# Capping a row gather at five rows in flight, in a two-block network kernel

### What is the reference?

```python
e = (i1 * PEER_NKEYS + i2).reshape(TOK_BLOCK, PEER_HEADS * K)      # 256 tokens x 128 picks
gate = jax.nn.softmax(best_s, axis=-1).reshape(TOK_BLOCK, PEER_HEADS * K)
u = expert_u[e]
act = jax.nn.gelu(jnp.einsum('td,ted->te', xb, u), approximate=False)
coef = (gate * act.astype(jnp.float32)).astype(xb.dtype)
return jnp.einsum('te,ted->td', coef, expert_v[e])
```

### What does the change do?

Before GpSimd issues row n (n of 5 and more), it waits until row n-5 has landed in its buffer. All other waits stay as they are, and so do the order of the rows and the buffers.

```diff
+IN_FLIGHT = 5
...
                 j, before = gather_row(b, which, r)
+                if ROW[b, which, r] >= IN_FLIGHT:
+                    landed, times = SLOT_AT[ROW[b, which, r] - IN_FLIGHT]
+                    pool.wait_ge(row_loaded[landed], 16 * (times + 1))
                 if ROW[b, which, r] in not_ahead_of:
                     wait_group(pool, not_ahead_of[ROW[b, which, r]])
                 if before:
```

### What did one profiled run look like?

How to read it: one execution, slowest core, us unless ns; L and a number is a source line. 1 busy time by engine, 2 the same in 40 slices (tenths; PEclk the granted TensorE clock), 3 DMA queues, 4 the chain that set the end, 5 groups by cost and what they waited for, 6 DMA issues and landing times.

```text
span 1551.2 us, 22197 instructions
## 1 busy us (share of the span) xinstructions
PE 1356.4 (87%) x8206; PEld 964.0 (62%) x8206; DVE 1044.2 (67%) x2068; ACT 548.9 (35%) x1048; POOL 535.6 (35%) x620
## 2 busy tenths in 40 slices
PE   8999999997999999999999977777777787777775
PEld 7988998897899889878888863222222232222221
DVE  5666774579777456987776799575757576664445
ACT  6656664457566444422244123030303030202010
POOL 8300000000000000000000367777777777777771
PEclk9999999998999999999999988999999999999998
DMA  8454656543666554321245699999999999999996
GB/s 253 147 164 140 186 190 204 190 136 109 190 190 199 194 190 136 108 85 57 74 143 179 220 382 416 416 416 414 415 415 416 415 414 416 416 416 414 416 416 246
DMA packets 184014, 408.93 MB, mean 264 GB/s; under 512 B 10674, under 2 KB 91868, under 8 KB 183916
## 3 DMA queue, kind: packets, MB, share of 16 engines
q0 software_dynamic: 74096, 269.52, 43.2%
q1 hardware_dynamic: 109516, 137.06, 27.4%
q10 hardware_dynamic: 304, 1.05, 0.2%
HBM read 406.54 MB, written 1.05 MB: 263 GB/s over the span
## 4 chain that ended last, share of the span: by engine, by line
PE 49%; POOL 28%; issue 10%; DVE 8%; DMA 3%; ACT 1%; DVEq 0%; POOLq 0%; ACTq 0%
POOL arena L914 12%; PE banks L2254 11%; PE banks L2255 11%; PE banks L2256 11%; POOL wring L914 9%; POOL h_raw L914 4%; PE banks L2733 4%; PE banks L2498 3%; POOL sq L914 2%; PE banks L2595 2%; PE banks L2489 1%; DVE w_a_low L1412 1%; DMA wring<-in_expert_v_dram,eidx 1%; DMA arena<-in_expert_v_dram,eidx 1%; DVE h_raw L1660 1%
## 5 line engine op out<-in xcount | busy, mean ns | idle before, releaser
L914 POOL DMA_INDIRECT arena<-in_expert_u_dram,eidx x117 | 111.6, 954 | 674.0 <-DVEq L2073 636.1
L1412 DVE TENSOR_TENSOR w_a_low<-wring,w_a_high 128x1024 fp32r<-128x1024 f32 x192 | 236.2, 1233 | 121.4 <-ACT w_a_high L957 116.6
L2770 PE MATMUL banks<-arena 128*128 128x512 f32 x416 | 202.8, 614 | 59.5 <-DMA arena<-in_expert_v_dram,eidx 53.0
L957 ACT ACTIVATE w_a_high<-wring 128x1024 fp32r<-128x1024 f32 x192 | 201.1, 1052 | 123.7 <-PE banks L2256 120.8
L2254 PE MATMUL banks<-h_high,w_a_high 128*128 128x256 f32 (+1 forms) x832 | 238.1, 286 | 0.9 <-DVE h_low L1434 0.6
L2255 PE MATMUL banks<-h_low,w_a_high 128*128 128x256 f32 (+1 forms) x832 | 235.0, 282 | 0.0
L2256 PE MATMUL banks<-h_high,w_a_low 128*128 128x256 f32 (+1 forms) x832 | 233.5, 281 | 0.0
L2089 DVE CUSTOM_DVE_ANT_0 arena<-arena,banks 128x1024 f32<-128x1024 f32 x117 | 141.7, 1219 | 88.6 <-DMA arena<-in_expert_u_dram,eidx 87.5
L2770 PEld LDWEIGHTS banks<-arena 128*128 128x128 f32 x416 | 72.6, 192 | 190.1 <-issue 168.5
L2770 PE MATMUL banks<-wring,arena 128*128 128x512 f32 x308 | 148.6, 608 | 44.7 <-DMA wring<-in_expert_v_dram,eidx 38.7
L2254 PEld LDWEIGHTS banks<-h_high,w_a_high 128*128 128x128 f32 x832 | 156.2, 188 | 2.9 <-issue 1.3
(11 more groups left out here) (404 smaller groups left out, 2408.9 us busy)
## 6 DMA issues: line engine op xcount, KB each, us to landing
wring<-in_mlp_w_dram SPq DMA_DIRECT2D x64, 1024.0 KB, 5.3
wring<-in_w_in_dram SPq DMA_DIRECT2D x19, 1024.0 KB, 5.1
wring<-in_sb_w_qkv_dram SPq DMA_DIRECT2D x11, 1024.0 KB, 7.7
wring<-in_rg_w_in_dram SPq DMA_DIRECT2D x8, 1024.0 KB, 5.3
wring<-in_w_q_dram SPq DMA_DIRECT2D x8, 1024.0 KB, 5.4
wring<-in_sb_w_o_dram SPq DMA_DIRECT2D x4, 1024.0 KB, 5.0
wring<-in_rg_w_o_dram SPq DMA_DIRECT2D x4, 1024.0 KB, 5.0
wring<-in_w_o_dram SPq DMA_DIRECT2D x4, 1024.0 KB, 6.4
```

What stands on the lines that cost most here:

```text
L914: g.indirect_dma_start(out=grow(j), out_offset=None, in_=(expert_u, expert_v)[which][0], in_offset=bass.IndirectOffsetOnAxis(ap=eidx[:, tt ...
L957: a.activation(unit(n, 0), raw_unit(n), ACT.Copy).then_inc(w_high, 1)
L1412: v.tensor_tensor(unit(n, 1), raw_unit(n), unit(n, 0).bitcast(F32), ALU.subtract).then_inc(w_split, 1)
L2770: last = mm(y_banks[tt][half][:, :], diag[n % DIAGS], grow(j)[:, 512 * half:512 * (half + 1)], start=False, stop=True, skip_group_check=True)
```

### What were the times without the change?

| | |
|---|---|
| time, median of 3 runs | 1553.03 us (1551.53 to 1555.63) |
| the profiled execution, time | 1552.93 us |
| the profiled execution, span of the core | 1551.2 us |
| GpSimd issues the first row, the last row | 872.69 us, 1520.72 us |
| busy: TensorE, VectorE, ScalarE, GpSimd | 87%, 67%, 35%, 35% |
| moved by the software DMA queue (the gather) | 269.52 MB |
| mean DMA rate over the span | 264 GB/s |

### Faster or slower?

The edit cost 0.99% of the run time.

| | before | after |
|---|---|---|
| time, median of 6 runs | 1553.76 us (1551.53 to 1556.87) | 1569.38 us (1567.44 to 1571.7) |
| the profiled execution, time | 1552.93 us | 1573.46 us |
| the profiled execution, span | 1551.2 us | 1571.7 us |

The ratio is 1.0099, 95% interval 1.0084 to 1.0113: the kernel is slower by 1.0%, or 15.6 us.

What follows compares the result with a forecast made beforehand. The gather was taken as bound by DMA, 1.28 us a row; five rows cover 6.4 us against a 4.9 us round trip, so engines stay saturated. Nothing removed, nothing added: 1554 us, range 1549 to 1590.

Steps and rivals of the forecast that it cites:

- likeliest case: Whole kernel: time stays within 0.3% at 1554 us, nothing removed from the path and nothing added; chance 0.58.
- slower case: Gather under load: a row's own latency nearer 6.6 us, 6.9 us by five, 47 us more, 1600 us; slower chance 0.34.
- the lead buys nothing: Gather: DMA rate is the same at landing times of 9.6 and 20.3 us, so rows beyond those feeding the engines buy nothing.
- the added wait is hidden: GpSimd's issue of rows: the wait instruction costs nothing, since row 40 has two waits and still a 0.30 us gap.
- the start of the gather does not matter: Gather's start, sharing engines with the projection's loads: a queue of five still has something to send at every moment.
- The round trip of 4.9 us: Gather rows: 4.6 us to land from an almost empty queue plus about 0.3 us after release, leaving 1.5 us of slack.

### Why was the prediction right in its range and wrong in its likeliest case?

The prediction gave 1554 us, with a range of 1549 to 1590 and chances of 0.58 for no change and 0.34 for slower. The kernel took 1569.38 us against 1553.76, ratio 1.0099 (1.0084 to 1.0113). The range held it, the likeliest case did not happen. The sum behind the forecast had no term for the 15.6 us; the range held them because it was left wide for the slower case.

**The main cause.** With five rows in flight the round trip of a row just fits and has nothing to spare. From row 40 to the last a row landed every 1.3089 us and not every 1.2786, which is 14.3 us. Under a steady flow a row takes 6.0 us to land, and a blocked GpSimd starts the next one 0.26 us after the release: 6.3 us, and five rows at the 1.26 us between undisturbed landings last 6.3 us. An interruption of GpSimd or of a single row then leaves the DMA engines with too little to do, and it is not made up. The depth is shown as the cause by runs that change nothing else. With the same wait and another cap the kernel took 2220 us (2 rows), 1690.7 (4), 1569.4 (5), 1557.2 (6), 1555.6 (8) and 1555.9 (20), beside 1554 to 1555 with no cap.

**That the lead buys nothing: right for most of it.** The prediction said that the DMA rate is the same whether a row lands 10 or 20 us after its issue, so that rows beyond those needed to feed the engines are worth nothing. The cap of 8 cut the time to landing from 13.6 to 9.3 us (medians of 1000 to 1500 us), and the time stayed within the measurement (1.0006, 0.9996 to 1.0015).

**That the added wait is hidden: right.** It was read from a row with two waits and an unchanged gap of 0.30 us. With the wait in place before every row from row 20 on, but a cap that never binds, the kernel took 1555.86 us, ratio 1.0005 (0.9996 to 1.0015).

**That the start of the gather does not matter: right within 2 to 3 us.** With the cap from row 40 on only, the kernel took 1569.32 us (ratio 1.0096, 1.008 to 1.0113), all of the loss within the measurement.

**The round trip of 4.9 us: the term that was mis-sized.** It was 4.6 us, from a row issued when the queue was almost empty, plus 0.3 us from a release to the start of the next row. Five rows at 1.28 us last 6.4 us, so the prediction had 6.4 - 4.9 = 1.5 us in hand. Measured round trips are 5.2 us with two rows in flight (2 x 2.5975) and 6.2 us with four (4 x 1.550), while the engines moved only 339 GB/s; with five it is 6.0 + 0.3 us. So at five rows almost nothing was in hand. With a sixth row, 1.28 us more, the kernel took 1557.15 us. The Trainium skill, "DMA: Bandwidth & Descriptors", section "Anatomy of one DMA — SWDGE (gpsimd) path", gives about 2.0 us plus the bytes over 436 GB/s for one DMA of GpSimd, which for 512 KB is an estimate of 3.2 us, or 4.1 us with the 0.94 us of the instruction before it. The first row of the gather agrees with the second figure (4.2 us), but the rows in the stream took 5.9 to 6.0 us, so that sum is for a DMA by itself.

**The interruptions were left out of the sum.** The prediction worked with means per row. In the trace of before GpSimd, which runs ahead, is never seen to stop; once it has to wait for rows, it stops at eleven fixed rows for 0.69 to 1.69 us where 0.26 us is usual. About 8.7 of the 14.3 us that the landings from row 40 to row 511 lost lie right behind these stops, which is a reading of the traces (no run took the stops out); the other 5.6 us lie at late rows, longer instructions of GpSimd and small gaps, and were not told apart.

**The slower case had the right mechanism and the wrong form.** It priced a longer round trip (6.9 us by five, 1.38 us a row, 1600 us) as a uniform slowdown. The undisturbed steps did not grow like that: the median step between landings went from 1.265 to 1.273 us only, and a row took 6.0 us to land and not 6.6. Of the 14.3 us, 11.1 come from landings over 1.5 us after the one before, of which there were 32 and not 10.

### What carries over to other kernels?

Price a cap on transfers in flight by the round trip in the stream, not by that of a transfer that found the queue empty, and want a good interruption's worth on top: here 5 rows just covered the round trip and lost 1.0%, 6 lost 0.15%, and with 8 no loss could be measured. Between "just covers" and "one fewer" lies a cliff (1569 to 1691 us), so a cap is to be tried on both sides. The profile of an engine that runs ahead does not show how it will behave once it has to wait for what it issued: with the cap of 20 rows, whose waits are the same but never hold, none of the eleven stops is there.

### What did the runs show of the hardware that was not expected?

- A row of 512 KB takes longer to land with more rows in flight even while the DMA engines move less than the 415 GB/s that they can: 5.0 us in the median with two in flight (203 GB/s), 5.9 us with four (339 GB/s). Why, no run here shows.
- The DMA share of the profile falls less than the rate: 1.03 at 415 GB/s before, 0.94 at 339 with four rows in flight, 0.68 at 203 with two. With four rows the share is 9% lower and the rate 18%, so a lack of work is read from the rate and not from the share.
- GpSimd's eleven stops. Six of them (96, 160, ... 416) are the first u row of a block, where a third wait stands before the row; five are 89 rows apart, which no wait of the program explains. The first kind shows 0.69 to 0.93 us, the second 1.29 to 1.69 us, with two, four or five rows in flight alike. The profile lists instruction transfers in the gather, but their times do not single out these rows, so what holds GpSimd there stays open. The Trainium skill, "Runtime: NRT & Kernel Launch", section "Instruction fetch mechanics", says that an engine's instructions are refilled in blocks of 16 KB and that crossing a block is mostly hidden; no run here ties the five stops to that.

The profile's list of DMA queues in the kernel after, where the instruction transfers stand:

```profile
q8 instruction: 60, 0.98, 0.3%
...
q14 instruction: 42, 0.34, 0.1%
```

The columns are packets, MB and share of the engines' time. In the kernel before the first line is the same, and q14 has 38 packets.
